# A down projection of eight block products, and the same by seven with sums formed in place

## The chip, the cores and the metric

The kernel runs on the eight NeuronCores of one Trainium2 chip, one batch element to a core, with no traffic between cores. The metric is the device time of the slowest core in microseconds. TensorE multiplies, VectorE and ScalarE read its PSUM banks, GpSimd and SyncE only issue DMAs here.

## The reference

One encoder block with D = 2048, 2048 tokens a sequence and d_ff = 5632. The change touches the last part:

```
h2  = rmsnorm(x) * (1 + sc2) + sh2
act = silu(h2 @ w_gate) * (h2 @ w_up)      # (2048, 5632)
x   = x + g2 * (act @ w_down)              # w_down (5632, 2048)
out = rmsnorm(x) * final_g
```

## The kernel before

A `Plan` writes out one list of steps; each engine's program (`tensor`, `scalar`, `vector`, `gpsimd`, `sync`) walks the list and carries out its part of each step, so the list sets the order on every engine and every queue. `w.wait_ge(*at(...))` waits for a named event.

**Gate and up** (`gateup`) already runs 2x2 products by seven multiplications. For each of 44 pairs (`GU_SEQ`) the products go in the order `PROD` = 1, 2, 6, 5, 7, 3, 4, each of 16 matmuls of 512 columns in the two banks at `TURN` or banks 0 and 1; ScalarE takes snapshots of partial results, VectorE adds them and forms weight and token sums (`ssum` at L1724, `tsum` at L1702). The products of silu and up are stored in fp16 to `actd`, four token tiles (`tt`) of 512 tokens by 44 slabs of 128 features. `w_down` is cast to fp16 in DRAM (`wsc`) by 24 casting DMAs. The transposes of the last 128 tokens of h2 (`norm2_b(NCH - 1, ...)`) stand behind product 2 of the first pair; they need the normalization of L1659.

**Down** (`down`), before: for each token tile `tt` (4) and each quarter `db` of 512 output columns (4), six steps `dn` run 8 slabs (4 in the last) by 4 token groups `m` into four PSUM banks (L1147). The activations of a whole tile lie in six chunks, two tiles alternating (`chload`, SyncE's queue); the weights come through a ring of five 1 MB pieces on GpSimd's queue (`ringload`, L1902). The last quarter of the last tile runs one token group after the other (`dnlast`, L1159). After a quarter, `fin` multiplies each PSUM bank by g2 (L1774) and adds it to the fp32 tile `xo[m]` (L1776); ScalarE sums squares (L1378). `finm` normalizes a 128-token row group (L1788; for the last tile L1790 and L1793, and ScalarE at L1388) and SyncE stores it; `xoload` then loads the next x into the same home.

Of the kernel before, what the change touches and what calls it, by code (L numbers as in the profile page):

```python
# [14 lines left out]
D = 2048  # L15
# [8 lines left out]
NDS = 6  # L24
# [109 lines left out]
PROD = (1, 2, 6, 5, 7, 3, 4)  # L134
TURN = (4, 6, 2)
# [4 lines left out]
class Plan:  # L140
# [465 lines left out]
    def ring_load(self, kind, key):  # L606
        k = len(self.ring)
        self.ring.append(key)
        self.add("ringload", k, kind, key)
        return k  # L610

    def gateup(self):
        self.ring = []
        self.ring_end = {}
        ndown = 0
        for q_, (jp, p) in enumerate(GU_SEQ):
            xb, zb = TURN[q_ % 3], TURN[(q_ + 1) % 3]
            for i in PROD:
# [8 lines left out]
                if q_ == 0:  # L627
                    if i == 2:
                        self.norm2_b(NCH - 1, 0, 2, True)
                        self.norm2_b(NCH - 1, 1, 3, True)  # L630
                        self.add("cload4")
                        self.add("ssum", 0, 0, 3)
                        self.add("ssum", 0, 1, 3)
                        self.add("tsum", 0, 3)
                    elif i == 6:
                        self.add("ssum", 0, 0, 4)
                        self.add("ssum", 0, 1, 4)
                    elif i == 5:
                        self.add("tsum", 0, 4)
                elif q_ == 1:  # L640
                    if i in (1, 6, 5, 7):
                        self.add("tsum", 1, {1: 1, 6: 2, 5: 3, 7: 4}[i])
                    if i == 3:
                        self.add("cact4")
                for nj, which in SUMS_MID.get((jp, p, i), ()):
# [8 lines left out]
            if p == 1 or jp == 1:  # L654
                for _ in range(2 if jp <= 4 else 1):
                    if ndown < 4 * NDS:
# [15 lines left out]
        assert ndown == 4 * NDS  # L672
# [4 lines left out]
    def down(self):  # L677
        self.add("xoload", 0)
        for tt in range(4):
            if tt < 3:  # L680
                for g_ in range(NDS):
                    self.add("chload", tt + 1, g_, None)
            for db in range(4):
                bo = 4 * (db % 2)
                last = tt == 3 and db == 3
                fr = [self.bank(bo + m, "dne", tt, db, m) for m in range(4)]
                if last:
                    for jg in range(NDS):
                        self.add("lastload", jg)
                    for m in range(4):  # L690
                        self.add("dnlast", m, bo, fr[m])
                        self.add("fin", tt, db, m, bo)
                        self.add("finm", tt, m, *self.stat("fo", tt, m))
                else:
                    for jg in range(NDS):
                        k = self.ring_load("down", ("down", db, jg, tt))
                        self.ring_end[k] = ("dnmm", tt, db, jg)
                        self.add("dn", tt, db, jg, k, bo, fr if jg == 0 else None)
                    for m in range(4):
                        self.add("fin", tt, db, m, bo)  # L700
                        if tt == 3 and db == 2:
                            self.add("gain", m)
            if tt < 3:
                for m in range(4):
                    self.add("finm", tt, m, *self.stat("fo", tt, m))
                self.add("xoload", tt + 1)


def build_nc():
    nc = bass.Bass("TRN2", target_bir_lowering=False)  # L710

    def din(name, shape, dt=F32):
# [24 lines left out]
    wsc = nc.dram_tensor("wsc", [4 * NDS, 128, 4096], F16).ap()  # L737
# [122 lines left out]
    ring = [ar.at(o_, (4096,), F16) for o_ in (o_x1 + 16384, o_W[2], o_KV0, o_x1 + 8192, o_W[1])]  # L860
# [3 lines left out]
    fg_bc = ar.at(o_ct1, (D,), F32)  # L864
    o_ch = [[o_T[0], o_T[0] + 8192, o_T[2], o_T[2] + 8192, o_hT, o_hT + 8192],
            [o_T[1], o_T[1] + 8192, o_T[3], o_T[3] + 8192, o_hT + 16384, o_X]]
    chunk = [[ar.at(o_, (4096,), F16) for o_ in r_] for r_ in o_ch]
    xo = [ar.at(o_, (D,), F32) for o_ in (o_x1, o_KV0 + 8192, o_W[0], o_CS)]
    junk5 = ar.at(o_X + 12288, (512,), BF16)
# [9 lines left out]
    def nslab(jg):  # L879
        return min(8, NFC - jg * 8)  # L880
# [22 lines left out]
    def tensor(e):  # L903
# [16 lines left out]
        for kind, *a in plan.steps:  # L920
# [216 lines left out]
            elif kind == "dn":  # L1137
                tt, db, jg, k, bo, fr = a
                w.wait_ge(*at("ring", k))
                w.wait_ge(*at("ch", tt, jg))  # L1140
                if fr:
                    for f_ in fr:
                        w.wait_ge(*at(*f_))
                sl, ch = v512(ring[k % 5]), v512(chunk[tt % 2][jg])
                for i in range(nslab(jg)):
                    for m in range(4):
                        ins = e.matmul(PS[bo + m][:, :], lhsT=ch[:, i, m * 128:(m + 1) * 128], rhs=sl[:, i, :],  # L1147
                                       start=(jg == 0 and i == 0), stop=(jg == NDS - 1 and i == nslab(jg) - 1))
                ins.then_inc(*done("pe", "dnmm", tt, db, jg))

            elif kind == "dnlast":
                m, bo, fr = a
                w.wait_ge(*at(*fr))
                for jg in range(NDS):
                    w.wait_ge(*at("last", jg))
# [1014 lines left out]
```

## Time and profile before

| | us |
|---|---|
| median of three runs | 2751.25 (2750.46 to 2753.14) |
| profiled execution | 2778.1 |
| its span, slowest core (3) | 2776.3 |
| spans of the other cores | 2732.5 to 2774.7 |
| TensorE busy on core 3 | 2677.9 (96%) |
| VectorE, ScalarE busy | 1181.9 (43%), 786.3 (28%) |
| DMA | 425.02 MB, mean 153 GB/s |

Times in profile rows are microseconds from the span's start unless marked ns; PE is TensorE, PEld its weight load, DVE VectorE, ACT ScalarE, POOL GpSimd, SP SyncE. Busy time of pipelined matmuls overlaps; what one matmul costs in a full stream is the stretch divided by the count. `<-` in brackets names what ended the idle time before an instruction. Queue q0 is GpSimd's, q1 SyncE's.

### The profile page before, as it was taken

To read this page: it belongs to the slowest core of one execution; us is meant where nothing else is said; L and a number is where in the kernel's file an instruction comes from. 1 tells how busy PE (TensorE), PEld (TensorE's weight loads), DVE (VectorE), ACT (ScalarE), POOL (GpSimd) and SP (SyncE) were. 2 spreads that over 40 slices of the span, in tenths; PEclk is the share of its full clock that TensorE was granted. 3 is DMA by queue.
4 is the path that set the end of the run, shared out by engine and by line. 5 is a ranking of instruction groups with operands and counts; after the bars stand their busy time and mean duration, and the time that the engine had idled before them with its cause. 6 is when DMAs were issued, how large, how long until landed. Compare 5 with 4: busy or idle time off the path is not lost.

```text
span 2776.3 us, 39018 instructions; the slowest of 8 cores (2732.5 to 2776.3 us)
## 1 busy us (share of the span) xinstructions
PE 2677.9 (96%) x14800; PEld 1329.4 (48%) x14800; DVE 1181.9 (43%) x2010; ACT 786.3 (28%) x1476; POOL 128.2 (5%) x240
## 2 busy tenths in 40 slices
PE   3899999999999999999999999999999999999998
PEld 2446465656655444444444444444444444444443
DVE  3575554545456656334444443444433112121313
ACT  5524353525355333222222222222222000000001
POOL 0000000000000000000000000000000000000010
PEclk8899999999999998889999999999999999999999
DMA  9986677675565757477674646546244847869573
GB/s 294 276 132 131 130 124 139 121 136 106 110 153 165 236 178 161 72 122 111 107 121 80 103 84 112 101 83 107 53 77 167 277 164 244 272 206 298 182 253 134
DMA packets 82343, 425.02 MB, mean 153 GB/s; under 512 B 9968, under 2 KB 18288, under 8 KB 41456
## 3 DMA queue, kind: packets, MB, share of 16 engines
q0 software_dynamic: 34496, 233.32, 43.9%
q1 hardware_dynamic: 47088, 185.01, 20.2%
q10 hardware_dynamic: 576, 4.19, 0.4%
q8 instruction: 121, 1.98, 0.3%
q14 instruction: 62, 0.51, 0.1%
HBM read 495.37 MB, written 91.23 MB: 211 GB/s over the span
## 4 chain that ended last, share of the span: by engine, by line
PE 89%; DMA 4%; DVE 4%; issue 1%; ACT 1%; DVEq 0%; SPq 0%; POOL 0%; ACTq 0%; POOLq 0%
PE ps L1132 39%; PE ps L1147 21%; PE ps L912 13%; PE ps L1095 7%; PE ps L1006 3%; PE ps L1159 1%; DMA arena<-x 1%; DMA arena<-w_ada 1%; PE ps L1059 1%; PE ps L934 1%; PE ps L1029 1%; DMA arena<-w_in 1%; DVE arena L1593 1%; ACT arena L1182 1%; PE ps L1105 1%
## 5 line engine op out<-in xcount | busy, mean ns | idle before, releaser
L1132 PE MATMUL ps<-arena 128*128 128x512 f16 x4928 | 1093.8, 386 | 0.0
L1132 PEld LDWEIGHTS ps<-arena 128*128 128x128 f16 x4928 | 489.1, 99 | 603.4 <-issue 96.2
L1147 PE MATMUL ps<-arena 128*128 128x512 f16 x2640 | 570.0, 379 | 0.0
L912 PE MATMUL ps<-arena 128*128 128x512 bf16 x1984 | 450.3, 382 | 8.6 <-DMA arena<-w_in 3.2
L1147 PEld LDWEIGHTS ps<-arena 128*128 128x128 f16 x2640 | 258.3, 98 | 311.5
L1734 DVE TENSOR_TENSOR arena<-ps,arena 128x512 f32<-128x512 f32 x264 | 182.2, 691 | 497.4 <-PE ps L1132 491.4
L912 PEld LDWEIGHTS ps<-arena 128*128 128x128 bf16 x1984 | 191.2, 98 | 225.3 <-issue 16.9
L1362 ACT ACTIVATE arena<-ps 128x512 f32<-128x512 f32 x264 | 157.6, 597 | 406.1 <-PE ps L1132 406.1
L1774 DVE TENSOR_TENSOR arena<-ps,arena 128x512 f32<-128x512 f32 x64 | 44.0, 687 | 454.3 <-PE ps L1147 339.9
L1095 PE MATMUL ps<-arena 128*128 128x512 bf16 x1024 | 228.0, 379 | 0.0
L1378 ACT ACTIVATE arena<-arena 128x512 bf16<-128x512 f32 x64 | 40.3, 630 | 527.6 <-DVE arena L1776 525.6
L1366 ACT ACTIVATE arena<-arena 128x512 f32<-128x512 f32 x132 | 83.1, 629 | 317.2 <-DVE arena L1734 317.2
L1095 PEld LDWEIGHTS ps<-arena 128*128 128x128 bf16 x1024 | 98.5, 98 | 110.6
L1724 DVE TENSOR_TENSOR arena<-arena 128x1024 f16<-128x1024 f16 x176 | 117.2, 688 | 9.7 <-DVE arena L1724 0.9
L1006 PE MATMUL ps<-arena 128*128 128x256 bf16 x1024 | 116.0, 273 | 0.0
L1593 DVE SCALAR_TENSOR_TENSOR arena<-arena,ps 128x512 f32<-128x512 f32 x112 | 83.4, 744 | 68.9 <-PE ps L1029 33.5
L1006 PEld LDWEIGHTS ps<-arena 128*128 128x128 bf16 x1024 | 99.2, 98 | 11.9
L1744 DVE TENSOR_TENSOR arena<-arena 128x512 f16<-128x512 f32 x132 | 91.4, 692 | 27.6 <-DVE arena L1734 25.0
L1293 ACT ACTIVATE arena<-arena 128x512 bf16<-128x512 f32 x120 | 74.2, 625 | 69.5 <-DVE arena L1593 63.6
L1646 DVE TENSOR_TENSOR arena<-ps,arena 128x512 f32<-128x512 f32 x64 | 44.2, 690 | 79.7 <-PE ps L1095 78.7
L1902 POOL DMA_DIRECT2D arena<-wsc x90 | 47.5, 528 | 587.9 <-PE ps L1147 485.9
L1277 ACT ACTIVATE arena<-ps,arena 128x512 bf16<-128x512 bf16 x64 | 42.2, 659 | 109.9 <-PE ps L1018 109.7
(127 smaller groups left out, 1689.6 us busy)
## 6 DMA issues: line engine op xcount, KB each, us to landing
arena<-wsc POOLq DMA_DIRECT2D x80, 1024.0 KB, 8.1
arena<-w_ada POOLq DMA_DIRECT2D x40, 1024.0 KB, 12.8
arena<-x SPq DMA_DIRECT2D x28, 1024.0 KB, 12.7
arena<-w_gate POOLq DMA_DIRECT2D x22, 1024.0 KB, 10.7
arena<-w_up POOLq DMA_DIRECT2D x22, 1024.0 KB, 16.8
actd<-arena SPq DMA_DIRECT2D x88, 256.0 KB, 7.0
arena<-w_in POOLq DMA_DIRECT2D x20, 1024.0 KB, 17.3
wsc<-w_down POOLq DMA_DIRECT2D x20, 1024.0 KB, 25.6
```

The source lines that it names most:

```text
L912: ins = e.matmul(PS[b][:, :], lhsT=sl[:, kc, fc * 128:(fc + 1) * 128], rhs=hT[tt][:, kc, :], start=(kc == 0), stop=(kc == KC - 1))
L1006: ins = e.matmul(PS[b][:, j * 256:(j + 1) * 256], lhsT=hT[n // 4][:, kc, (n % 4) * 128:(n % 4) * 128 + 128], rhs=sl[:, kc, :], start=(kc = ...
L1095: ins = e.matmul(PS[b][:, :], lhsT=lh, rhs=v512(wo[db * 2 + kc // 8])[:, kc % 8, :], start=(kc == 0), stop=(kc == KC - 1))
L1132: ins = e.matmul(PS[b + which][:, :].rearrange("p (a b) -> p a b", b=128), lhsT=weight_form(jp, which, i, kc), rhs=token_form(p, i, kc), s ...
L1147: ins = e.matmul(PS[bo + m][:, :], lhsT=ch[:, i, m * 128:(m + 1) * 128], rhs=sl[:, i, :], start=(jg == 0 and i == 0), stop=(jg == NDS - 1 ...
L1293: e.activation(out=o, in_=S32[i % 2], func=AF.Copy).then_inc(*done("act", "cast", h, dirn, n))
L1362: e.activation(out=snap[which], in_=PS[b + which][:, :], func=AF.Copy).then_inc(*done("act", name, q_, which))
L1366: e.activation(out=snap[0], in_=snap[0], func=AF.Silu).then_inc(*done("act", "sg", q_, t_))
L1593: e.scalar_tensor_tensor(out=S32[i % 2], in0=S32[(i - 1) % 2], scalar=cdec[:, col:col + 1], in1=PS[b][:, :], op0=ALU.mult, op1=ALU.add).th ...
L1724: e.tensor_tensor(out=o, in0=i0, in1=i1, op=op).then_inc(*done("dve", "ss", jp, which, i))
L1734: e.tensor_tensor(out=snap[which], in0=PS[b + which][:, :], in1=snap[which], op=ALU.add).then_inc(*done("dve", c, q_, which))
L1744: e.tensor_tensor(out=ast[q_ % 2][:, th, jj, :], in0=snap[1], in1=snap[0], op=ALU.mult).then_inc(*done("dve", "am", q_, t_))
```

## The change

The down projection becomes one level of a Strassen scheme in the variant with shared sums. The 5632 features split into halves of 22 slabs, a token tile of 512 into two halves of 256, and output columns into two halves; block q = 2 tt + j covers tile tt, with the column quarters j and j + 2. Each of the eight blocks is seven products of 22 slabs by two halves (44 matmuls of 512 columns), in the order 1, 2, 6, 5, 7, 3, 4 and on the banks that gate-up uses. Each operand is cut into pieces of 8, 8 and 6 slabs (`CUT`), so waits go by piece.

- **Weights.** Four blocks (11, 12, 21, 22) of 2.88 MB a block q are loaded by SyncE (`wfload`) into four homes that turn from block to block (`HOMES`); a home is refilled when the product that last read it is done (11 behind product 5, 12 behind 7, 21 behind 3, 22 behind 4). VectorE forms the sums in place (`dssum` 1, 2, 4, 3). Sum 1 (21 + 22) is formed for q = 0 and 1, stored to `wsc` by GpSimd and reloaded for the later tiles in place of 21.
- **Tokens.** Four quadrants of 22 x 256 fp16 values a partition, 1.44 MB each, read from `actd` in runs of 256 values (`bfload`, SyncE). Their sums (`dtsum` 1 to 4) are formed in place too. At an odd q all four quadrants of the next tile are loaded, at an even q two again.
- **Outputs.** ScalarE copies three partial results, VectorE joins, scales by g2 and adds to `xo` (`join22`, `take`). `xoload` and the stores of `out`, except those of the last tile, move from SyncE's queue to GpSimd's.
- **Ends.** The last product runs half 0 fully, then half 1. In the first gate-up pair the last transposes and `cload4` move from behind product 2 to behind product 6.

```diff
@@ gateup, first pair @@
                     if i == 2:
-                        self.norm2_b(NCH - 1, 0, 2, True)
-                        self.norm2_b(NCH - 1, 1, 3, True)
-                        self.add("cload4")
...
                     elif i == 6:
...
+                        self.norm2_b(NCH - 1, 0, 2, True)
+                        self.norm2_b(NCH - 1, 1, 3, True)
+                        self.add("cload4")
@@ gateup, end @@
-            if (jp, p) == (21, 0):
-                for g_ in range(NDS):
-                    self.add("chload", 0, g_, q_)
+            if q_ == NQ - 3:
+                self.add("wfload", 0, 11, 0, 3)
+                self.add("bfload", 0, 11)
+                self.add("wfload", 0, 12, 0, 1)
+                self.add("bfload", 0, 21)
+            elif q_ == NQ - 2:
+                self.add("wfload", 0, 12, 1, 3)
+                self.add("bfload", 0, 12)
@@ down @@
+        self.add("bfload", 0, 22)
+        for s in range(3):
+            self.add("wfload", 0, 21, s, s + 1)
+            self.add("wfload", 0, 22, s, s + 1)
+        for m in range(4):
+            self.add("xoload", 0, m)
+        for q in range(8):
...
+            product(1)
+            if j == 0:
+                if tt > 0:
+                    self.add("dtsum", q, 1)
+                self.add("dtsum", q, 2)
+            for s in range(3):
+                if tt == 0:
+                    self.add("dssum", q, 1, s)
+                self.add("dssum", q, 2, s)
+            if j == 0 and tt > 0:
+                for m in range(2):
+                    self.add("finm", tt - 1, m, *self.stat("fo", tt - 1, m))
+                    self.add("xoload", tt, m)
+            product(2)
+            self.add("dtsum", q, 3)
+            product(6)
+            for s in range(3):
+                self.add("dssum", q, 4, s)
+            product(5)
+            if q < 7:
+                if j == 1:
+                    self.add("bfload", q + 1, 12)
+                self.add("wfload", q + 1, 11, 0, 3)
+            for s in range(3):
+                self.add("dssum", q, 3, s)
+            self.add("take", q, 11, zb)
+            product(7)
+            if q < 7:
+                self.add("bfload", q + 1, 11)
+                self.add("wfload", q + 1, 12, 0, 3)
+            self.add("join22", q, xb)
+            self.add("dtsum", q, 4)
+            self.add("take", q, 22, xb)
...
+            product(3)
+            if q < 7:
+                if j == 1:
+                    self.add("bfload", q + 1, 22)
+                self.add("wfload", q + 1, 21, 0, 3)
+            self.add("take", q, 12, 0)
+            if j == 1:
+                for m in (2, 3):
                     self.add("finm", tt, m, *self.stat("fo", tt, m))
+                    if tt < 3:
+                        self.add("xoload", tt + 1, m)
+            product(4)
+            if q < 7:
+                self.add("bfload", q + 1, 21)
+                self.add("wfload", q + 1, 22, 0, 3)
+            self.add("take", q, 21, xb)
@@ sync, a token quadrant @@
+                for s, (c0, c1) in enumerate(CUT):
+                    if q > 0:
+                        w.wait_ge(*at(*dp(q - 1, {11: 7, 21: 4, 12: 5, 22: 3}[blk], s)))
+                    src = actd[tt].rearrange("p (a b) -> p a b", b=512)[:, kh * 22 + c0:kh * 22 + c1, th * 256:(th + 1) * 256]
+                    e.dma_start(out=BF[blk][s], in_=src).then_inc(*(landed(f"dbf{blk}", "bf", q, blk) if s == 2 else landed(f"dbf{blk}")))
```

## Rows read from the trace of the kernel before

**Rows 1.** The spans and clocks of two cores:

```profile
core 0: 2746.6 us, clock 0.990
...
core 3: 2776.3 us, clock 0.977
```

**Rows 2.** Windows ahead of the stage: one of core 3, then core 0:

```profile
1120.00:1140.00 20.00, 20.00 (x78) 8.31 (x77) 2.77 (x4) 4.84 (x8) 0.00 (x0) 0.81 0.04 14
...
core 0: us, PE busy (x) PEld busy (x) DVE busy (x) ACT busy (x) POOL busy (x), PEclk, DMA share, GB/s
1040.00:1120.00 80.00, 75.88 (x374) 35.69 (x374) 56.59 (x84) 27.36 (x48) 2.76 (x4) 0.98 0.69 144
1120.00:1240.00 120.00, 120.00 (x558) 54.38 (x557) 52.21 (x80) 29.74 (x49) 6.90 (x13) 1.00 0.80 132
```

**Rows 3.** The chain that ended last: start, us, what:

```profile
2159.38 569.80 PE ps L1147 x2640
2729.18 38.00 PE ps L1159 x176
```

**Rows 4.** Groups by form in 2159:2776 (count, busy, mean ns, idle before):

```profile
L1776 DVE TENSOR_TENSOR arena<-arena 128x512 f32<-128x512 f32 x64 | 44.3, 693 | 7.0 <-DVE arena L1774 0.5
...
L1378 ACT ACTIVATE arena<-arena 128x512 bf16<-128x512 f32 x64 | 40.3, 630 | 527.6 <-DVE arena L1776 525.6 <-DVE arena L1782 2.0
...
L1788 DVE SCALAR_TENSOR_TENSOR arena<-arena 128x2048 f32<-128x2048 f32 x12 | 28.2, 2351 | 1.6 <-DVE arena L1784 0.5
```

**Rows 5.** The window of the whole stage, core 3, columns as in rows 2:

```profile
2159.00:2767.00 608.00, 608.00 (x2818) 275.54 (x2816) 126.86 (x179) 54.45 (x145) 48.48 (x92) 1.00 0.69 230
```

**Rows 6.** VectorE's fp16 sums, by source line and in the page's groups:

```profile
L1702 DVE TENSOR_TENSOR arena<-arena x8: 2280/2284/2293, 1028.2 to 1112.1; 128x4096 f16<-128x4096 f16 x8
...
L1724 DVE TENSOR_TENSOR arena<-arena 128x1024 f16<-128x1024 f16 x176 | 117.2, 688 | 9.7 <-DVE arena L1724 0.9
```

**Rows 7.** DMA in 2200:2225, in 2325:2400 and in 2645:2665:

```profile
GB/s 315 341 328 367 301 328 341 315 328 354 367 354 315 315 328 354 341 367 354 413 419 439 406 380 367 328 354 341 301 367 315 354 321 308 354 302 269 374 433 446
DMA packets 1341, 8.75 MB, mean 350 GB/s; under 512 B 146, under 2 KB 146, under 8 KB 402
...
DMA packets 3335, 23.82 MB, mean 318 GB/s; under 512 B 360, under 2 KB 360, under 8 KB 500
...
q1 hardware_dynamic: 1776, 12.86, 53.9%
q0 software_dynamic: 1554, 10.90, 44.4%
...
DMA packets 891, 6.52 MB, mean 326 GB/s; under 512 B 96, under 2 KB 96, under 8 KB 96
```

**Rows 8.** DMA in 2.5:5, where the 512-byte rows of the identity land:

```profile
DMA packets 160, 0.20 MB, mean 79 GB/s; under 512 B 16, under 2 KB 144, under 8 KB 144
...
q1 hardware_dynamic: 144, 0.07, 9.1%
```

**Rows 9.** DMA in 2105:2111.5, one store of 256 KB:

```profile
q1 hardware_dynamic: 144, 0.26, 10.2%
...
actd<-arena SPq DMA_DIRECT2D x1, 256.0 KB, 2.0
```

**Rows 10.** DMA issues of the program: size, median us to landing:

```profile
out<-arena SPq DMA_DIRECT2D x12, 1024.0 KB, 9.3
```

**Rows 11.** The timeline around the last transposes: start, us, what, idle before:

```profile
1065.64 1.29 DVE L1659 TENSOR_SCALAR arena<-arena 128x2048 f16<-128x2048 f32 x1
...
1067.08 1.87 PE L1105 MATMUL ps<-arena 128*128 128x128 f16 x16 [3.98 <-DVE arena L1659]
```

**Rows 12.** The timeline of the end:

```profile
2760.75 6.42 PE L1159 MATMUL ps<-arena 128*128 128x512 f16 x29
...
2771.32 0.48 DVE L1793 TENSOR_SCALAR arena<-arena 128x512 f32<-128x512 f32 x1
```

More of the change, by code:

```diff
@@ L134 @@
 PROD = (1, 2, 6, 5, 7, 3, 4)
+CUT = ((0, 8), (8, 16), (16, 22))
+HOMES = [(0, 1, 2, 3)]
+for _ in range(7):
+    a_, b_, c_, d_ = HOMES[-1]
+    HOMES.append((c_, a_, b_, d_))
 TURN = (4, 6, 2)
@@ L644, in gateup @@
                         self.add("cact4")
+                if q_ == NQ - 1 and i == 7:
+                    self.add("dtsum", 0, 1)
                 for nj, which in SUMS_MID.get((jp, p, i), ()):
@@ L671, in gateup @@
                                       (sb, self.bank(sb, "bc", 5, 2)), (sb + 1, self.bank(sb + 1, "bc", 5, 3))])
-        assert ndown == 4 * NDS
+        assert ndown == 24
         self.add("fgload")
     def down(self):
[L678 to L704, printed above, removed]
-                    self.add("finm", tt, m, *self.stat("fo", tt, m))
-                self.add("xoload", tt + 1)
@@ L709, in build_nc @@
+        for m in range(2):
+            self.add("finm", 3, m, *self.stat("fo", 3, m))
 def build_nc():
@@ L1135, in tensor @@
                     ins.then_inc(*done("pe", "pr", q_, i, which))
[L1137 to L1155, printed above, removed]
-                    w.wait_ge(*at("ch", 3, jg))
-                    sl, ch = v512(chunk[0][jg]), v512(chunk[1][jg])
-                    for i in range(nslab(jg)):
-                        ins = e.matmul(PS[bo + m][:, :], lhsT=ch[:, i, m * 128:(m + 1) * 128], rhs=sl[:, i, :],
-                                       start=(jg == 0 and i == 0), stop=(jg == NDS - 1 and i == nslab(jg) - 1))
-                ins.then_inc(*done("pe", "dnlastmm", m))
@@ L1371, in scalar @@
                     e.activation(out=sg21, in_=PS[b][:, :], func=AF.Silu).then_inc(*done("act", "sg", q_, 21))
[L1373 to L1379 removed]
+            elif kind == "dprod":
+                q, i, b, _ = a
+                if i in (1, 6, 5):
+                    snap, name, was, free = {1: (s1, "dsnap1", 11, ("xof", q - 1, 21)), 6: (s2, "dsnap2", 12, ("xof", q - 1, 12)),
+                                             5: (s3, "dsnap3", 22, ("xof", q - 1, 22))}[i]
+                    for h in range(2):
+                        if q == 0:
+                            w.wait_ge(*at("am", NQ - 1, was))
+                        else:
+                            w.wait_ge(*at(*free, h))
+                        w.wait_ge(*at("dpe", q, i, h))
+                        e.activation(out=snap[h], in_=PS[b + h][:, :], func=AF.Copy).then_inc(*done("act", name, q, h))
+            elif kind == "take":
+                q, c, _ = a
+                db, m0 = q % 2 + (2 if c in (21, 22) else 0), 2 if c in (12, 22) else 0
+                for h in range(2):
+                    w.wait_ge(*at("xof", q, c, h))
+                    if squared:
+                        w.wait_ge(*at(*squared))
+                    squared = ("fss", q, c, h)
+                    e.activation(out=junk5, in_=xo[m0 + h][:, db * 512:(db + 1) * 512], func=AF.Square,
+                                 accum_out=ssq[:, (m0 + h) * 4 + db:(m0 + h) * 4 + db + 1]).then_inc(*done("act", "fss", q, c, h))
             elif kind == "finm":
```

309 lines of the change are left out of this document (221 added, 88 removed).

## The prediction

> **What bounds the kernel now.** I read the spans and clocks of all cores first [rows 1]: the profiled program's slowest core is core 3, 2776.3 us, while core 0 needs 2746.6. The windows say why [rows 2]: core 3 was granted 0.81 of the clock in 1120:1140, where core 0 had 1.00; core 3 fits 78 matmuls in 20 us, 3.90 per us, core 0 has 4.65 per us. That clock costs 0.19 us in each, so some 160 us of it are the whole difference of 30 us; it lies ahead of the changed stage, where the clock is 1.00 [rows 5]. The profiled run lasted 2778.1 us, 1.8 more than its span. Without the low clock it would be about 2748, and the median of the runs shown is 2751.25. So I work the sum on core 3's span and take it off 2751.25.
>
> Then the chain of work [rows 3]: the down projection is one unbroken run of TensorE, 569.80 us for 2640 matmuls and 38.00 for the last 176. 607.8 / 2816 = **0.2158 us each**, nothing between them. In the groups of that stage [rows 4] VectorE and ScalarE wait for TensorE. The window of the stage [rows 5] has 127 us of VectorE in 608, and DMA engines busy 0.69 of the time at 230 GB/s; keep that one in mind. TensorE sets the end; every other resource has slack, DMA least.
>
> **Matmuls removed.** Before: 16 groups of 4 x 44 = 2816. After: 8 blocks x 7 products x 22 slabs x 2 halves = 2464. All keep 512 columns. 352 x 0.2158 = **-76.0 us**.
>
> **VectorE's new work.** A full piece of a weight sum is 4096 fp16 columns; the trace has that very operation, 2.28 us [rows 6], and 1024 columns take 0.69. The slope is 0.52 ns a column over 0.16 us fixed, so a 3072 piece is 1.76, a weight sum 2 x 2.28 + 1.76 = 6.3, a token sum (2048, 2048, 1536 columns) 3.4. Per block: three weight sums 19.0, two token sums 6.8, 22 joins, scalings and additions at 0.69 [rows 4] 15.2, two normalizations at 2.5 5.0: 46 us; an even block adds up to two token sums (53), block 0 and block 1 a fourth weight sum. Seven products are 7 x 44 x 0.2158 = 66.5 us. VectorE fits. In order, too: after block end, the last addition, two token sums and the sum for product 6 end 16 us in, product 6 is due at 19.0; the sum for product 7 starts when product 6 ends and its first piece is needed 9.5 us later. I cost it at nothing, because TensorE's other products cover it. Lost cover would show as waits of products 6 and 7 on VectorE. ScalarE's six copies and eight squares are under 12 us a block, also covered.
>
> **DMA, the disputed part.** Weights stay at 16 x 5.77 = 92 MB, but tokens, now loaded as quadrants, go from 23 to 24 x 1.44 = 35 MB, and x, out and a stored weight sum add 34 and 6. That is 167 MB in eight blocks of 66.5 us, 314 GB/s, against 230 now. What can the queues give? With all 16 engines busy the stage shows 350 GB/s when mostly loads run, 318 when stores and x run too, 326 at the last x load [rows 7]. So the average fits by a few per cent, and only order decides.
>
> Quadrants come in 512-byte runs. The nearest row: 128 such packets and 16 tiny ones took 9.1% of 16 engines over 2.5 us [rows 8], 3.64 / 128 = 28 ns each. From above, 2 KB packets took 10.2% over 6.5 us, 83 ns each, and a lone 256 KB landed 2.0 us after issue [rows 9], of which 8 x 83 ns is transfer and 1.3 us fixed. I take 28 ns, the row of the same size. A quadrant has 2816 packets, 176 an engine: 4.9 us (83 ns would make it 14.6). A weight block of 2.88 MB at 326 GB/s takes 8.85 us.
>
> The Trainium skill speaks to the packet price (DMA: Bandwidth & Descriptors, Why small descriptors are slow): about 3 cycles of the internal bus are added to each packet's 32-byte beats. By my reading that makes 19 beats of 16 for 512 bytes, an estimate of 19% extra; the sum would stay on the cheap side, as with 28 ns.
>
> **Change of token tile (three times, from an odd to an even block).** A home is refilled only when its last reader is done, so the loads bunch behind products 5, 7, 3 and 4. Count from the old block's end T; products 5, 7, 3 end at T-28.5, T-19, T-9.5. One queue, in order: quadrant 12's last piece to T-27.2, weights 11 to T-18.3, quadrant 11 to T-13.4, weights 12 to T-4.5, quadrant 22 to T+0.4, weights 21 to T+9.3, quadrant 21 to T+14.2, landed T+15.5. Product 2 needs quadrant 21 at T+9.5: **6 us late** with this queue alone. At the same time GpSimd's queue stores out tile 2 (normalized about T-2) and then loads its x, stores tile 3, loads x. A store landed in 9.3 us in the stage [rows 10]; the two queues shared the engines evenly there, 53.9% and 44.4% [rows 7]. Before T+15 that takes at least one MB (3.2 us) and at most four (12.9). So 0 at the best rate and no overlap, up to 19. I take 10. Nothing hides it: product 6 follows in order. Each pause may also cost clock: the wait at 1063 us [rows 11] left 0.98 over an 80 us window on core 0 [rows 2], 1.6 us, a stretch at the lower of the two levels, 1.2 GHz. I add 2. Three times 12: **+36**.
>
> From an even to an odd block only two quadrants are loaded. The same walk ends quadrant 21 at about T+4 and lands at T+6: 0, at worst 3 each.
>
> **Start of the stage.** Homes of weights 21 and 22 and quadrant 22 are free only when gate-up ends (T). After T: the final gain 1.05 MB, quadrant 22 1.44, weights 5.77, x 4.19 = 12.45 MB; at 350 GB/s 35.6 us, from T+1, landed T+38. The last piece then needs a sum and a difference, 2 x 1.76 = 3.5, and product 6 its last 12 matmuls, 2.6: T+44, where undisturbed product 6 ends at T+28.5. A stall of **16**; were x to yield the engines entirely it would be 4, at 326 GB/s it is 18. Three short waits in place of one may bring a low clock twice: +3. **+19**. That removes none of the old start, which had no gap [rows 3].
>
> **The moved transposes.** In the first gate-up pair the last tile's transposes stand behind product 2; TensorE waited 3.98 us for the normalization that ended at 1066.93 [rows 11]. Behind product 6, 3.5 us of matmuls go into that gap; product 6 needs sums that were made long before. Their evictions are then due within product 5 and the next pair, where both engines have room. **-3.5** and the low clock with it, -2: **-5.5** (0 to -7).
>
> **The end.** Half 0 of the last product ends 4.7 us early, half 1 at TensorE's end, so beside the chain shown [rows 12] come a second tile's scaling, addition and statistics. **+1.5** (0 to 3).
>
> Sum: -76.0 + 36 + 19 - 5.5 + 1.5 = -25. Predicted 2751.25 - 25 = **2726 us**, the profile's span by 25 under 2776 if the 0.81 episode returned, else near 2722.
>
> **Rivals.**
> R1, loads keep ahead: if engines give near what single slices of those windows show (over 390 GB/s), quadrant 21 lands before T+9.5. For it: no core's neighbour need be in its own bunch then. Against: 318 to 350 for whole windows. Only the start's 19 remains: -76 - 5.5 + 19 + 1.5 = -61, **2690**.
> R2, small packets yield to large ones: where both queues have work, a 28 ns packet waits for one of about 330 ns, and quadrant 21 for all four MB of the other queue. Stall 6 + 13 = 19 and 2 of clock, three times 21: **2753**, no change. The Trainium skill (DMA: Bandwidth & Descriptors, Queues, rings and completion order) has engines alternate between queues by packet; how many small runs make one is not in these rows. The even shares of rows 7 are of 8 KB rows on both sides.
> R3, the other side: a 512-byte packet under load costs more than alone. Per change 3.3 quadrants, 580 packets an engine, are in line; 25 us are used up when each costs 25 / 3 / 580 = 14 ns more. **Beyond 42 ns the kernel is slower**; at 83 it is 580 x 55 ns = 32 us a change, 10 at the start: **2832**. For it: the traffic of eight cores at once; against it: the only row of that size.
> R4, VectorE decides: if the fp16 sums ran at the fp32 price of 0.69 per 512, a weight sum would be 12, a block 63 to 70 us: up to 4 us on four blocks and late starts, about **2740**. Against it: rows 6 is the same shape.
>
> **How the numbers follow.** Forecast 0.52, R1 0.20, R2 0.11, R3 0.10, R4 0.03, anything else 0.04. About 0.2% (5.5 us) is what a measurement tells from none. Slower: R3, a part of R2, 0.13. Same: most of R2 and the forecast's upper edge, 0.10. Faster 0.77. The forecast's own range: start 4 to 22, changes 3 x 4 to 3 x 19, the rest as bounded: 2700 to 2748. With R1 below and R2 above, R3 outside: **2688 to 2754**.
>
> **What the profile after would show.** 2464 matmuls at 0.216; waits of product 6 on VectorE in block 0 worth 16 us, their chain going back to weight loads; waits of product 2 on a token DMA at blocks 2, 4, 6 near 10 us; none at odd blocks; VectorE about 400 us in the stage; DMA share above 0.9. The wait of 4 us at the transposes nearly gone. Wrong would be: token loads taking over 8 us alone, products 5, 7, 3 waiting, or waits at each block.

## The result, and the profile after

| us | before | after |
|---|---|---|
| median (4 runs each, same chip) | 2750.86 (2749.07 to 2753.14) | 2770.79 (2768.69 to 2775.07) |
| ratio | | 1.0074 (95%: 1.0057 to 1.0091) |
| span of the profiled execution | 2776.3 (core 3) | 2770.6 (core 3) |

**Slower by 20 us**, where 2726 was forecast: the wrong sign, and outside the range. Every row below is of the changed kernel unless its sentence names another. First the spans and clocks, which answer to [rows 1]:

```profile
core 0: 2741.6 us, clock 0.982
core 1: 2767.2 us, clock 0.978
core 2: 2745.5 us, clock 0.977
core 3: 2770.6 us, clock 0.975
core 4: 2740.9 us, clock 0.982
core 5: 2769.9 us, clock 0.979
core 6: 2739.6 us, clock 0.980
core 7: 2762.3 us, clock 0.977
```

Two groups: one core of each pair 0/1, 2/3, 4/5, 6/7 needs about 2741, the other about 2768. Part of that split is old: in the kernel before, the cores of pairs 0/1, 4/5 and 6/7 lie about 13 us apart, and here the slower core of each pair already enters the stage 7 to 10 us later (2126.8 to 2131.7 against 2117.3 to 2123.0). The rest arises in the stage. Next TensorE's timeline of core 3 from the end of gate-up (start, us, what, idle before it and who ended it); before, this was one unbroken run [rows 3]:

```profile
2131.65 19.16 PE L1229 MATMUL ps<-arena 128*128 128x512 f16 x88
2169.90 6.01 PE L1229 MATMUL ps<-arena 128*128 128x512 f16 x16 [19.09 <-DVE arena L1898]
2176.32 3.61 PE L1229 MATMUL ps<-arena 128*128 128x512 f16 x16 [0.41 <-DVE arena L1898]
2181.47 116.71 PE L1229 MATMUL ps<-arena 128*128 128x512 f16 x540 [1.53 <-DVE arena L1898]
2321.44 134.84 PE L1229 MATMUL ps<-arena 128*128 128x512 f16 x616 [23.26 <-DMA arena<-actd]
2476.94 135.59 PE L1229 MATMUL ps<-arena 128*128 128x512 f16 x616 [20.66 <-DMA arena<-actd]
2631.44 125.65 PE L1229 MATMUL ps<-arena 128*128 128x512 f16 x572 [18.91 <-DMA arena<-actd]
```

The waits stand where the prediction put them: product 6 of block 0 for a weight sum, and product 2 of blocks 2, 4 and 6 for quadrant 21. The odd blocks have none. But the last three are about twice what was forecast. The stretch behind a wait is also a little slower: 134.84 / 616 = 0.2189 us a matmul against 116.71 / 540 = 0.2161, with a granted clock of 0.90 in 2321:2341. The same waits in sum (engine, line, releaser: us, times, longest), core 3 first, then core 0, the faster kind:

```profile
PE ps L1229 <- DMA arena<-actd: 62.8, 3, 23.3
PE ps L1229 <- DVE arena L1898: 21.0, 3, 19.1
```

```profile
PE ps L1229 <- DMA arena<-actd: 43.6, 3, 15.0
PE ps L1229 <- DVE arena L1898: 18.5, 2, 16.4
```

83.9 us on the one, 62.1 on the other; the metric is the slower. The window of the stage, core 3, answers to [rows 5], columns as there:

```profile
2132.00:2757.00 625.00, 541.14 (x2464) 242.37 (x2461) 381.40 (x364) 78.10 (x187) 18.09 (x34) 0.93 0.75 247
```

The 2464 matmuls are as forecast, and VectorE's 381 us are near the 400. The DMA share is only 0.75, where more than 0.9 was expected: the mean says there was room, and the loads still came too late three times. So look at the bunch alone. This is the DMA of core 3 in 2254:2322, from the first transfer of the bunch to the landing of quadrant 21 (busy tenths and GB/s in 40 slices, then the two queues: packets, MB, share):

```profile
DMA  0271989999999476989998999998899989999999
DMA packets 13309, 18.56 MB, mean 273 GB/s; under 512 B 388, under 2 KB 11652, under 8 KB 12036
...
q1 hardware_dynamic: 12858, 15.25, 76.7%
q0 software_dynamic: 448, 3.28, 12.4%
```

The engines are near 0.9 all along, and move less than the 326 GB/s that the forecast used. To see the neighbour, take 2260:2300, each core counted from its own start, on the cores of one pair, core 2 and then core 3:

```profile
DMA packets 9341, 12.95 MB, mean 324 GB/s; under 512 B 278, under 2 KB 8182, under 8 KB 8477
```

```profile
DMA packets 8541, 10.91 MB, mean 273 GB/s; under 512 B 235, under 2 KB 7607, under 8 KB 7863
```

597 GB/s for the pair; cores 0 and 1 moved 13.12 and 11.35 MB in the same stretch, 612, and the other two pairs 602 and 608. All eight cores reach the tile change within some 15 us, and in each pair the one that enters the stage later gets less. When the earlier core's bunch is over, the later one speeds up, though its packets are as short as before. Here is 2310:2322, core 2 and then core 3:

```profile
DMA packets 393, 2.56 MB, mean 213 GB/s; under 512 B 56, under 2 KB 56, under 8 KB 160
```

```profile
DMA packets 3299, 4.31 MB, mean 359 GB/s; under 512 B 106, under 2 KB 2922, under 8 KB 3031
```

The other three pairs show the same: 351, 336 and 352 GB/s beside 205, 201 and 205. But 600 is not the most that a pair can move. In 2200:2225 of the kernel before, core 3 moved 350 GB/s [rows 7] and core 2 beside it 334, 684 in all; in the other two windows of rows 7 the pair moved 639 and 645:

```profile
DMA packets 1305, 8.34 MB, mean 334 GB/s; under 512 B 160, under 2 KB 160, under 8 KB 416
```

So the rates of [rows 7] already had a loading neighbour beside them, but few short packets. The Trainium skill (DMA: Bandwidth & Descriptors, Specifications) gives about 358 GB/s to a core, from 716 for a stack that two share. No sum here reaches 716; 684 is the nearest.

GpSimd's issues in that stretch (start, us, line, what, idle before and releaser):

```profile
2288.39 0.53 POOL L2079 DMA_DIRECT2D out<-arena  x1 [43.20 <-DVE arena L1937]
2299.04 0.54 POOL L2072 DMA_DIRECT2D arena<-x1d  x1 [10.12 <-DMA out<-arena]
2299.57 0.53 POOL L2079 DMA_DIRECT2D out<-arena  x1
2317.42 0.54 POOL L2072 DMA_DIRECT2D arena<-x1d  x1 [17.32 <-DMA out<-arena]
```

An x waits for its store's landing, 10 and 17 us; store, x and store, 3.2 MB, run ahead of quadrant 21. At the end, TensorE's last matmul ends at 2757.1, and VectorE is in a normalization of another token group:

```profile
2756.27 2.35 DVE L1943 SCALAR_TENSOR_TENSOR arena<-arena 128x2048 f32<-128x2048 f32 x1
2758.54 1.28 DVE L1924 TENSOR_TENSOR arena<-ps,arena 128x512 f32<-128x512 f32 x2
...
2764.64 0.75 DVE L1945 SCALAR_TENSOR_TENSOR arena<-arena 128x512 f32<-128x512 f32 x1
```

The last scaling starts 1.4 us late and its chain runs for two token groups: 13.5 us from the last matmul to the end of the span, against 9.1 in [rows 12].

### The profile page after: what moved, and what is told of

Its sections match the earlier page's. It is cut to its first block, busy times and chain, and to the rows that moved or that the text cites. A ratio compares the mean times of both kernels' runs of the same rounds, so it can differ in the third digit from the quotient of the medians.

```text
span 2770.6 us, 38981 instructions; the slowest of 8 cores (2739.6 to 2770.6 us)
## 1 busy us (share of the span) xinstructions
PE 2582.8 (93%) x14448; PEld 1288.9 (47%) x14448; DVE 1443.3 (52%) x2204; ACT 813.2 (29%) x1522; POOL 95.2 (3%) x178
## 4 chain that ended last, share of the span: by engine, by line
PE 82%; DMA 6%; SPq 4%; DVE 4%; issue 2%; ACT 2%; DVEq 0%; ACTq 0%; POOL 0%; POOLq 0%
PE ps L1188 38%; PE ps L1229 16%; PE ps L968 13%; PE ps L1151 7%; SPq L2250 3%; PE ps L1062 3%; DMA arena<-actd 1%; DMA arena<-x 1%; DMA arena<-w_ada 1%; SPq L2229 1%; PE ps L1115 1%; DMA arena<-cs 1%; DMA arena<-wsc 1%; PE ps L990 1%; PE ps L1085 1%
## 5 line engine op out<-in xcount | busy, mean ns | idle before, releaser
L1188 PE MATMUL ps<-arena 128*128 128x512 f16 x4928 | 1066.0, 379 | 3.0 <-ACT arena L1437 3.0
L1188 PEld LDWEIGHTS ps<-arena 128*128 128x128 f16 x4928 | 482.5, 98 | 585.2 <-issue 5.7
L1229 PE MATMUL ps<-arena 128*128 128x512 f16 x2464 | 541.6, 383 | 83.9 <-DMA arena<-actd 62.8
L1825 DVE TENSOR_TENSOR arena<-ps,arena 128x512 f32<-128x512 f32 x264 | 181.9, 691 | 469.1 <-PE ps L1188 461.0
L1229 PEld LDWEIGHTS ps<-arena 128*128 128x128 f16 x2464 | 242.7, 99 | 382.6 <-issue 98.4
L1437 ACT ACTIVATE arena<-ps 128x512 f32<-128x512 f32 x264 | 157.7, 598 | 385.7 <-PE ps L1188 385.7
L1898 DVE TENSOR_TENSOR arena<-arena 128x4096 f16<-128x4096 f16 (+1 forms) x78 | 163.5, 2112 | 67.6 <-DMA arena<-wsc 34.0
L1459 ACT ACTIVATE arena<-ps 128x512 f32<-128x512 f32 x48 | 28.7, 598 | 286.2 <-PE ps L1229 286.2
L1062 PEld LDWEIGHTS ps<-arena 128*128 128x128 bf16 x1024 | 99.2, 98 | 11.9
L1877 DVE TENSOR_TENSOR arena<-arena 128x2048 f16<-128x2048 f16 (+1 forms) x72 | 77.3, 1130 | 38.5 <-DMA arena<-actd 38.5
L1737 DVE TENSOR_TENSOR arena<-ps,arena 128x512 f32<-128x512 f32 x64 | 44.2, 691 | 79.7 <-PE ps L1151 78.6
```

What stands on the lines that cost most here:

```text
L1062: ins = e.matmul(PS[b][:, j * 256:(j + 1) * 256], lhsT=hT[n // 4][:, kc, (n % 4) * 128:(n % 4) * 128 + 128], rhs=sl[:, kc, :], start=(kc = ...
L1188: ins = e.matmul(PS[b + which][:, :].rearrange("p (a b) -> p a b", b=128), lhsT=weight_form(jp, which, i, kc), rhs=token_form(p, i, kc), s ...
L1229: ins = e.matmul(PS[b + h][:, :], lhsT=bf_[s][:, f_, h * 128:(h + 1) * 128], rhs=wf(q, wf_, s)[:, f_, :], start=(s == 0 and f_ == 0 and i ...
L1437: e.activation(out=snap[which], in_=PS[b + which][:, :], func=AF.Copy).then_inc(*done("act", name, q_, which))
L1825: e.tensor_tensor(out=snap[which], in0=PS[b + which][:, :], in1=snap[which], op=ALU.add).then_inc(*done("dve", c, q_, which))
L1898: e.tensor_tensor(out=o, in0=i0, in1=i1, op=op).then_inc(*done("dve", "ds", q, i, s))
```

## The experiments

Ratios are against the kernel before in the same call. In runs 9 to 16 the kernel before, too, had a lower clock on one die or both. "Late" is TensorE's wait of product 2 at the three tile changes.

**1. Long runs in the token loads.** `actd` is laid out by quadrants, so a piece is one run of 4 KB a partition; the stores, each now in two DMAs (not shown here), pay with runs of 512 bytes.

```diff
-src = actd[tt].rearrange("p (a b) -> p a b", b=512)[:, kh*22+c0:kh*22+c1, th*256:(th+1)*256]
+src = actd[tt][:, ((kh*2+th)*22+c0)*256:((kh*2+th)*22+c1)*256]
```

> The changed kernel, with actd laid out by quadrant: a token piece of 8 slabs is then one run of 4 KB a partition in place of eight of 512 bytes (6 slabs: 3 KB). The same bytes are loaded; the stores from gate-up, 88 of 256 KB, are cut into 512-byte runs in their place. Theory A (bytes decide: 14.4 MB of loads and 3 MB of out and x bunched in the last four products, at the 263 GB/s that the changed kernel reached): only the packet price goes, 31 ns against about 23 for 512 bytes, 580 packets an engine a change, so each of the three waits for quadrant 21 falls from about 21 to 16 us and the kernel from 2771 to about 2756. Theory B (short runs cost more than their packet price, by blocking SyncE's queue while they are issued and so leaving gaps before the weight loads behind them): each wait falls to 8 us or less, the start by 3, the kernel to about 2725.

Measured: 2764.35, 1.0040 (1.0020 to 1.0061). Late 18.8, 18.7 and 15.3 on core 1 and 2 to 10 on the fastest cores (3, 5 and 7), which then wait up to 10 more for a token sum. Part was paid back in gate-up, where VectorE now waits for the stores; core 1 enters the stage at 2135.2, 6 us later than core 1 of the changed kernel (core 1, waits of VectorE in 1100:2100):

```profile
DVE arena L1835 <- DMA actd<-arena: 37.2, 9, 15.0
```

**2. No other traffic at the tile change.** Stores of `out` and reloads of x for tiles 0 to 2 are left out; the tiles then keep adding to the first x.

```diff
-                    w.wait_ge(*at("xo", tt, m0 + h))
+                    w.wait_ge(*at("xo", 0, m0 + h))
...
-                else:
-                    w.wait_ge(*at("out", tt - 1, m))
+                if tt > 0:
+                    continue
```

> The changed kernel without the stores of out and the reloads of x for tiles 0 to 2 (they are left out; tile 0's homes go on being added to), so that GpSimd's queue carries nothing at the tile changes. Theory A (bytes decide): 3.2 MB less in line before quadrant 21, at 263 GB/s 12 us of each wait, so 21 falls to 9, three times, and the kernel to about 2735. Theory B (short runs on SyncE's queue decide): the queue's own walk stays, waits fall by the 4 us at most in which GpSimd's packets held engines, kernel about 2759. The start is the same in both, 21 us.

Measured: 2737.53, 0.9953 (0.9940 to 0.9967). Late 11.9, 12.4 and 9.6 on core 0, of the later kind, and on core 3 of the earlier kind:

```profile
2287.94 135.82 PE L1229 MATMUL ps<-arena 128*128 128x512 f16 x616 [5.89 <-DMA arena<-actd]
2428.56 135.48 PE L1229 MATMUL ps<-arena 128*128 128x512 f16 x616 [4.81 <-DMA arena<-actd]
2568.70 125.89 PE L1229 MATMUL ps<-arena 128*128 128x512 f16 x572 [4.65 <-DMA arena<-actd]
```

5 us is near the 6 that the prediction gave SyncE's queue alone. So GpSimd's traffic costs some 9 to 10 us a change on either kind (a mean of 21.0 becomes 11.3 on the later kind, 14.5 becomes 5.1 on the earlier). What is left of the split, 5 against 12, goes with the later start within the pair; that the neighbour's loads cause it is likely and not shown.

**3. x yields at the start.** The loads of the first x wait until the last weights of block 0 have landed.

```diff
                 if tt == 0:
+                    w.wait_ge(*at("wf", 0, 22, 2))
```

> The changed kernel, but the first four loads of x (4.2 MB) are issued only when the last weight piece of block 0 has landed. If the start's wait (21 us on core 3 in front of product 6) is the queue of bytes behind the end of gate-up, as forecast, 4.2 MB at 300 GB/s, 14 us, leave it: wait 7 to 9, kernel 2757. If the start is set by the order on VectorE (token sum, then pairs of weight sums behind the landed quadrant 22) rather than by bytes, it falls by less than 5, kernel 2766 or more. The tile changes stay at about 21 each.

Measured: 2767.23, 1.0052 (1.0037 to 1.0068). The first wait falls from 19.1 to 5.7 us on core 3, but product 2 of block 1 now waits 9.2, where it waited for nothing: the bytes have moved, not gone. With x yielding, the prediction had 4.

**4. One part alone.** The kernel before with only the transposes moved:

```diff
                     if i == 2:
-                        self.norm2_b(NCH - 1, 0, 2, True) ...
                     elif i == 6:
+                        self.norm2_b(NCH - 1, 0, 2, True) ...
```

> The kernel before with one part of the change alone: the last transposes and cload4 behind product 6 of the first gate-up pair. Forecast: the wait of 4.0 us goes but for 0.5, and the low clock behind it, 5.5 us in all: 2745. Rival: another wait takes its place (a later product of the first pairs waits for ScalarE's evictions or copies, or the normalization is still late), 2750 to 2752.

Measured: 2752.56 against 2751.21, ratio 0.9997 (0.9987 to 1.0007). Nothing. The timeline of core 0 shows why, where one wait of 4.02 us stood:

```profile
1064.58 3.61 PE L1132 MATMUL ps<-arena 128*128 128x512 f16 x16 [0.89 <-ACT arena L1362]
1068.03 1.06 PE L1105 MATMUL ps<-arena 128*128 128x128 f16 x16
1068.92 3.62 PE L1132 MATMUL ps<-arena 128*128 128x512 f16 x16
1073.48 6.85 PE L1132 MATMUL ps<-arena 128*128 128x512 f16 x31 [0.94 <-DVE arena L1702]
```

Product 6 waits for the snapshot of product 1's result and a later product for a token sum. At most 2.2 us of wait are gone, and none of it shows in the time.

**5 to 7. Only the order.** In run 5 quadrant 21 goes ahead of weights 21 in SyncE's queue at a tile change. In run 6 the stores of `out` wait until quadrant 21 has landed (its edit is shown). Run 7 has run 5's order and holds the stores longer, until weights 21 have landed, which there come behind quadrant 21.

```diff
                 if tt < 3:
                     w.wait_ge(*at("fo", tt, m))
+                    w.wait_ge(*at("bf", 2 * tt + 2, 21))
                     e.dma_start(out=out[r0:r0 + 128, :], in_=xo[m])
```

> The changed kernel with one order turned at the three tile changes: quadrant 21 of the next tile is loaded ahead of weights 21, not behind. The same bytes, the same homes. Theory A (the bunch of loads is served at some 265 GB/s, and product 2 waits for what stands at its end): 2.88 MB less ahead of quadrant 21, 11 us of each wait for it; product 6 then waits for the weights that now come later, up to 6 us. Net 5 to 11 a change on the slow core of each pair, kernel 2771 to 2738..2756. Rival C (the stage is bound by its bytes per tile, 40 MB in 155 us, whatever their order): the wait moves whole from product 2 to product 6, kernel 2765 to 2772.

> The changed kernel with the stores of out for a tile held back until the next tile's quadrant 21 has landed, and with them the loads of x behind them. No byte is left out. Theory A: the bunch is 3.2 MB shorter, as where the stores were left out (waits 12, 12, 10 on the slow core in place of 23, 21, 18), and the held transfers fit into the 14 us in which the queues were idle within a block and into the slack of even blocks: waits near 12, kernel about 2745. Rival C (bytes per tile bound it): the held transfers push the next loads, a new wait at the odd blocks' product 2 or for x on VectorE gives it back, kernel 2762 or more.

> Both edits: quadrant 21 ahead of weights 21, and the stores of out held until weights 21 have landed. Theory A: 6 MB less ahead of quadrant 21, 22 us at 265 GB/s, so product 2 does not wait (0 to 2 us) and product 6 waits 0 to 5: kernel 2771 - 3 x 18 = about 2717 to 2730. Rival C: 2755 or more, waits on x or on the odd blocks' quadrants in their place.

Measured: 2768.73, 1.0045 (1.0032 to 1.0058); 2798.83, 1.0159 (1.0144 to 1.0173); 2835.45, 1.0252 (1.0214 to 1.0291). In run 5 late is 13.7, 14.3 and 16.4 on core 0, and new waits on weight and token sums take the gain. In run 6 late is 13.1, 8.7 and 8.6, in run 7 3.7, 3.1 and 2.4, yet both are slower. Here are the two kinds of wait in run 7, core 0, TensorE's first and VectorE's then:

```profile
PE ps L1232 <- DVE arena L1880: 89.0, 3, 31.7
...
PE ps L1232 <- DMA arena<-actd: 9.2, 3, 3.7
```

```profile
DVE arena L1934 <- DMA arena<-x1d: 117.2, 6, 26.4
```

VectorE is in order: its addition of block 11 waits for x, behind the deferred stores; the token sum that product 4 needs stands behind that addition (L1877 of the changed kernel, L1880 here). A deferral needs the waiting addition moved too; that is run 15's edit.

**8. Run 7 with long runs.** VectorE writes its products as (half, slab, 256), so the stores have runs of 1 KB and a token piece is contiguous.

```diff
+dst = actd[p+2*th].rearrange("p (h t c) -> p h t c", h=2, t=2)[:, jp//11, :, 512*(jp%11):512*(jp%11)+512]
+e.dma_start(out=dst, in_=ast[q_ % 2][:, th])
```

> As the run with both edits, and token pieces of one contiguous run a partition (4 KB), stored from gate-up in runs of 1 KB (the staging home is laid out by halves) in place of the 512 bytes that cost the earlier such kernel waits of VectorE on its stores. Theory A: little is left to win at the tile changes, 580 packets of 8 ns, so 2 to 5 us in all under the kernel with both edits, mostly at the start. Theory B (short runs decide): 10 us or more under it. If the stores still hold VectorE in gate-up, it is no faster.

Measured: 2809.16, 1.0207 (1.0174 to 1.0240): 26 us under run 7, with product 4 waiting about 30 as before.

**9 to 12. Parts of a repair.** Run 9 is the changed kernel with run 8's layout, 10 adds stores of `out` in pairs ahead of the two x, 11 adds run 3's wait. Run 12 is the changed kernel with quadrants 12 and 22 of later tiles not loaded (the tiles compute with old ones), 2.88 MB less at a change.

> The changed kernel with actd laid out by quadrant and the staging home by halves: token pieces are loaded as one run of 4 KB a partition, and gate-up stores them in runs of 1 KB (the first such kernel stored in 512-byte runs and lost time in gate-up by it). Bytes are unchanged. Theory A (bytes decide): each tile change is 3 to 5 us shorter, nothing is lost in gate-up, kernel 2771 to 2755..2760. Theory B (short runs hold back the loads behind them, since SyncE issues a token piece over up to 15 us): 10 or more a change, kernel 2740 or less; the pair of kernels with both orders changed, where short runs were worth 26 us, speaks for it.

> As the run before, and GpSimd's queue stores two row groups of out one after the other before it loads x for them, where it stored one, waited for it and loaded its x. Held-back stores were harmful because VectorE then stood at the addition to x (100 to 126 us on a core) with the token sum of product 4 behind it. If that round trip also sets part of the present waits, x comes some 8 us earlier and the kernel is 3 to 10 us under the run before; if only the loads of SyncE's queue matter, nothing, or up to 5 us slower, as two stores stand together in the bunch.

> As the run before, and the first x loads behind block 0's last weight piece. In the changed kernel that took 14 us from the start's wait and gave 8 back as a wait of block 1's product 2 for its quadrant. With contiguous token pieces the block 1 wait should be under 4: 5 to 10 us under the run before. Rival: x comes too late for VectorE in block 0 and nothing is won.

> The changed kernel without the loads of quadrants 12 and 22 for tiles 1 to 3 (left out: the homes keep what they have, VectorE's sums run as before). At each tile change 2.88 MB and 5632 packets of 512 bytes are gone from SyncE's queue, and no other byte. Without out and x, 3.2 MB in 8 KB rows less, the kernel came to 2737.5. Theory A (bytes): about the same per byte, waits fall by 11 us each, kernel near 2740. Theory B (short runs): more per byte, waits of 0 to 3 even on the slow core, kernel 2715 or less.

Measured: 2836.66, 2847.69, 2836.76 and 2815.56, but the kernel before took 2849.17 there, 98 more than elsewhere, at a granted clock near 0.95. No ratio is to be had, and I don't read the order of the first three. Only the waits say something: in run 12 product 2 hardly waits at a tile change (0.6 us once on core 1, nothing elsewhere).

**13 to 16. The same question on another chip.** Runs 13 and 14 repeat 9 and 12. Run 15 is run 11 with the addition moved behind product 4's sum, run 16 that with run 6's wait.

```diff
-            self.add("take", q, 11, zb)
             product(7)
...
             self.add("dtsum", q, 4)
+            self.add("take", q, 11, zb)
```

> The kernel with contiguous token pieces once more: its run came from a chip whose clock was 0.95 in all programs of that call, the kernel before too (2849 us), so it can't be set beside the changed kernel. Theory A (bytes decide): waits for quadrant 21 of 16 to 19 on the slow core of a pair, ratio to before 1.001 to 1.004, about 2756 to 2762. Theory B (short runs decide): waits under 10 on all cores, ratio 0.997 or less, 2743 or less.

> The changed kernel without the loads of quadrants 12 and 22 for tiles 1 to 3 (left out), once more for the same reason; there product 2 did not wait at the tile changes on any core. Theory A (a byte is a byte): waits of about 10 to 12 on the slow cores as without out and x, 2738. Theory B (a byte in 512-byte runs costs more than twice one in 8 KB rows): waits of 0 to 4, 2715 to 2722.

> Contiguous token pieces, stores of out in pairs, the first x behind the first weights, and VectorE's additions of block 11 moved behind the token sum for product 4, so that an x that comes late holds up nothing for some 20 us. If the supply at the tile change and the start are what is left (theory A and B alike), the start gives 10 and the tile changes 3 to 5 each: 2735 to 2745 (ratio 0.994 to 0.998). If bytes over the whole tile bound it, no faster than 2755.

> The run before, and the stores of out for row groups 2 and 3 held until the next tile's quadrant 21 has landed. That failed earlier (2799) because VectorE waited for x in front of product 4's token sum. With the additions behind that sum x may come 20 us later: waits of product 2 under 8 on all cores, and none on VectorE: 2715 to 2730. If x is later than that too, product 4 or the next block waits on VectorE and it is slower than the run before.

Measured: 2885.51, 2887.45, 2900.35, 2865.88, before 2927.24; die 0 had a clock near 0.92 in each of them. What can be compared is the slowest core of die 1 in the executions where all its cores were above 0.968, a few each, as medians: before 2751.2 (8), run 13 2759.4 (6), run 14 2742.5 (4), run 15 2763.9 (6), run 16 2736.7 (4). So run 13 is 8 us behind the kernel before, where the changed kernel was 20. That leaves out what the clock took inside the stage: in the profiled execution of run 13 core 7's four long stretches take 23.7 us over 0.2158 a matmul, with a granted clock of 0.94 to 0.97, where core 3 of the changed kernel had 7.0. Its waits on core 7:

```profile
PE ps L1229 <- DMA arena<-actd: 45.7, 3, 16.5
```

The longest core has 45.7 where the changed kernel had 62.8: 5.7 a change for runs of 4 KB instead of 512 bytes. In run 14 it is 9.2 over all changes, with 5.5 of new waits for token sums (17 to 22 on cores 4, 5 and 6). There the two quadrants left out are worth 18 us of wait a change, where 2.88 MB at 292 GB/s would be 10; but both cores of a pair load less in that run, so it doesn't tell short runs from the neighbour's relief.

**17. Run 16 once more, for a ratio.**

> The kernel with all four orders (contiguous token pieces, stores of out in pairs and held until quadrant 21 has landed, first x behind the first weights, additions of block 11 behind product 4's token sum) once more, as its run fell on a chip with a low clock on one die. On the undisturbed die it needed 2737 us where the kernel before needed 2751, and its product 2 hardly waited. Expected here: waits of TensorE in the stage under 15 us on each core, ratio to before 0.993 to 0.996. If the waits alone set the stage it should be 0.985 or less (76 us of matmuls less, 15 of waits); then the other die's low clock has hidden part of the gain.

Measured: 2746.74 against 2763.49, **0.9945 (0.9927 to 0.9964)**: faster than the kernel before and, by the two ratios, than the changed one. Core 6, the slowest, waits only 5.25, 1.90, 1.82 and 0.77 us, yet its matmuls got slower:

```profile
2296.31 148.46 PE L1231 MATMUL ps<-arena 128*128 128x512 f16 x616 [1.90 <-DMA arena<-actd]
2446.59 146.58 PE L1231 MATMUL ps<-arena 128*128 128x512 f16 x616 [1.82 <-DMA arena<-actd]
```

0.241 and 0.238 us each. Windows of run 17, 45 to 85 us behind the first tile change: core 2, then core 6, with its gate-up ahead:

```profile
2340.00:2360.00 20.00, 19.33 (x90) 8.52 (x88) 14.87 (x12) 2.64 (x6) 0.00 (x0) 0.99 0.89 304
2360.00:2380.00 20.00, 20.00 (x94) 9.11 (x93) 9.80 (x5) 1.51 (x3) 0.00 (x0) 1.00 0.13 32
```

```profile
1200.00:2000.00 800.00, 799.88 (x3722) 364.63 (x3720) 350.86 (x538) 202.43 (x333) 31.22 (x59) 1.00 0.51 99
...
2340.00:2360.00 20.00, 20.00 (x83) 8.57 (x82) 13.63 (x20) 4.35 (x12) 0.00 (x0) 0.87 0.99 329
2360.00:2380.00 20.00, 20.00 (x85) 8.62 (x84) 14.16 (x11) 2.65 (x6) 0.00 (x0) 0.89 0.58 230
```

Core 6 had 799.88 us of matmuls in 800 at clock 1.00, and 0.87 to 0.89 here; cores 4, 5 and 7 show 0.87 to 0.90 in these two windows. Over the stage core 6 has 9.7 us of waits, 74 less than core 3 of the changed kernel, but its 2464 matmuls take 584.5 us in place of 541.6: the clock took 43 of the 74. Cores 0 to 3 lost less; core 3's matmuls take 555.9.

## Why the prediction was wrong

- **The matmuls.** 2464, and 531.7 us at 0.2158: right, -76.
- **Start of the stage, +19.** Waits of 21.0 us on core 3 and 18.5 on core 0 against 16, and 2.6 for the slow first 16 matmuls (6.01 us) against 3, 23.6 in all. Right in its mechanism, by run 3, and 5 too low.
- **Tile changes, +36. This is the step that failed.** On core 3 the waits are 62.8 us; the stretches behind them are 1.9, 2.7 and 2.2 us over 0.2158 a matmul, 6.8 against the 6 allowed for clock. 69.6 in place of 36. The place was right, and so was the 6 us for SyncE's queue alone (run 2, the earlier kind: 4.7 to 5.9). Two sizes in it were wrong. First, "at least one MB and at most four" from GpSimd's queue became 4 us, that is 1.3 MB; 3.28 MB came, 10 us at 326 GB/s, and run 2 measured 9 to 10. Second, the rate was kept for both ends of the range. In 2261:2321 core 3 moved 17.51 MB: 10028 packets of 512 bytes, which the forecast's 28 ns make 17.5 us, and 12.37 MB, which 326 GB/s make 37.9. That is 55.5 us for what took 60, so 4.5 us late. 6 + 10 + 4.5 = 20.5, measured 23.3, 20.7 and 18.9. The neighbour is the likely cause of the 4.5, by the split within each pair and the rates once the other core is done; no run silenced it, and the rates of [rows 7] had a loading neighbour, too. So the first size is shown by an experiment, the cause of the second is not.
- **Packets.** In 2270:2280 SyncE's queue took 79.1% of 16 engines for 2969 packets, 126.6 us of engine time. The 2826 short ones hold 1.45 MB; the other 0.89 MB at the 83 ns for 2 KB of [rows 9] take 36 us, which leaves 32 ns each. 28 was nearly right, and the 42 of R3 (short packets cost more under load) is not reached. Run 13 won 5.7 us a change on its longest core by longer runs. That is not beyond the packet price: at [rows 9]'s 83 ns for 2 KB, 512 bytes of a long run cost 21 ns, 11 less than 32, and in run 13's bunch a 4 KB packet took 159 ns in the median and 214 in the mean, 20 to 27 per 512 bytes. 5 to 12 ns on 580 packets are 3 to 7 us.
- **VectorE's sums** cost no wait beyond block 0 and 381 us of work: right. R4 (VectorE decides) is out, and so is R1 (loads keep ahead). R2 (small packets yield to large ones) came nearest in time, as most of GpSimd's four MB did come first, but its mechanism isn't in the trace. In 2290:2300, where a store of GpSimd's queue was under way on core 3 nearly all the time, the two queues had:

```profile
q1 hardware_dynamic: 2868, 1.86, 77.0%
q0 software_dynamic: 144, 1.05, 25.9%
```

SyncE's short packets took three quarters of the engines' time, some 20 of them for each 8 KB packet of the other queue.
- **The moved transposes, -5.5.** 0 by run 4. The gap went to two waits behind it.
- **The end, +1.5.** 4.4: the forecast counted the second token group but not VectorE's two normalizations ahead of it.

The misses, 34 + 5 + 5.5 + 3 = 47, on 2726 make 2773; measured 2770.8.

## What to carry over

A mean share of the DMA engines decides nothing when loads come in bunches: walk the bunch in bytes of all queues, and let the range hold a lower rate than an old stage with other packets showed. When a store is put off to let a load pass, follow what waits for the load behind that store and what stands behind that waiting instruction on its engine; runs 6 and 7 came out 23 and 49 us behind the changed kernel by their ratios, and run 17, with the addition moved and three more edits, gained. And when waits are gone, read the granted clock again: it took back more than half of what they gave on core 6. Short runs are worth a new layout where the writer can make them longer at no cost.

## What was not expected of the hardware

- **Within a pair of cores, the later one loads slower.** 597 to 612 GB/s for each of the four pairs in 2260:2300, DMA engines near 0.9 busy in the later core too; the later core got 273 to 288, the other 320 to 328. Once the earlier one was done, the later one got 336 to 359. With long packets a pair moved 684.
- **With the waits nearly gone the clock falls, by pairs of cores.** Run 17: 0.87 to 0.90 on all of cores 4 to 7 in 2360:2380, even on cores 5 and 7, whose DMA was idle, and 1.00 on cores 0 to 3, which had 0.91 to 0.99 in the window before. The trace's clock record shows what the windows average: stretches at 0.8125, 15 to 20 in the stage of each core, and none on any core of the changed kernel. Gate-up held 1.00 with TensorE full on all eight cores, so full TensorE alone does not do it here; the stage adds denser VectorE work and DMA. The Trainium skill (TensorE: Matmul & The Clock Gate, Part 1) tells of a limiter that takes a whole die to 13/16 of the clock under the matmuls of several of its cores, by current. The level agrees, 13/16 being 0.8125. That matmuls on all cores suffice, and that a die falls as one, does not hold here: in the kernel before core 3 had 0.81 and core 0 of the same die 1.00 [rows 2], and in run 14 the record has two such stretches in the stage of cores 4 and 5 and seven on cores 6 and 7. In the first of the two, core 5 and then core 7:

```profile
2279.00:2294.00 15.00, 15.00 (x59) 6.23 (x58) 14.09 (x16) 2.26 (x6) 1.58 (x3) 0.81 0.99 303
```

```profile
2279.00:2294.00 15.00, 14.88 (x69) 6.53 (x67) 12.31 (x14) 4.11 (x11) 0.53 (x1) 1.00 0.99 321
```

What sets it off here stays open, and with it how much of the removed waits can be kept.
